# A chunked recurrence on one Trainium2 core: chunks of 96 tokens against chunks of 16 and 64, with matmuls laid on quarters of the array

**Profiler page.** How to read it: one execution, slowest core, us unless ns; L and a number is a source line. 1 busy time by engine, 2 the same in 40 slices (tenths; PEclk the granted TensorE clock), 3 DMA queues, 4 the chain that set the end, 5 groups by cost and what they waited for, 6 DMA issues and landing times.

```text
span 1867.7 us, 33803 instructions
## 1 busy us (share of the span) xinstructions
PE 1769.7 (95%) x13927; PEld 1651.2 (88%) x13927; DVE 1155.5 (62%) x1839; ACT 879.5 (47%) x1555; POOL 400.6 (21%) x423
## 2 busy tenths in 40 slices
PE   7779999999999689899999999999999878999998
PEld 7766899999999568799996999999999865599998
DVE  7964577658664668725433766657665588566653
ACT  6464554554444465354452544444444433554442
POOL 1502211121111326444330311111111212021100
PEclk9885899999999779999996999999999986599999
DMA  7530365655555224200000455555555421045553
GB/s 243 159 102 1 102 191 182 194 178 170 172 179 180 78 91 124 69 1 2 2 2 23 141 175 178 182 160 180 173 178 182 144 68 35 1 147 171 179 181 113
DMA packets 67688, 235.08 MB, mean 126 GB/s; under 512 B 8272, under 2 KB 11472, under 8 KB 67536
## 3 DMA queue, kind: packets, MB, share of 16 engines
q1 hardware_dynamic: 66096, 231.29, 39.1%
q10 hardware_dynamic: 1440, 1.63, 0.4%
HBM read 230.80 MB, written 1.05 MB: 124 GB/s over the span
## 4 chain that ended last, share of the span: by engine, by line
PE 84%; DVE 11%; ACT 2%; issue 1%; POOL 1%; DMA 0%; DVEq 0%; POOLq 0%; ACTq 0%
PE ps L362 81%; PE ps L370 3%; DVE w_lo L1520 2%; DVE xraw L1517 1%; DVE cacc L1517 1%; DVE rT L1511 0%; DVE wk L2153 0%; DVE t L2150 0%; POOL QI L2326 0%; ACT w_hi L978 0%; DVE xs_lo L1520 0%; DVE hn L1517 0%; DVE sR L1517 0%; DVE kkT L1517 0%; DMA h<-x_dram 0%
## 5 line engine op out<-in xcount | busy, mean ns | idle before, releaser
L1520 DVE TENSOR_TENSOR w_lo<-w_raw,w_hi 128x1024 fp32r<-128x1024 f32 x434 | 594.2, 1373 | 75.6 <-ACT w_hi L978 75.5
L978 ACT ACTIVATE w_hi<-w_raw 128x1024 fp32r<-128x1024 f32 x434 | 455.9, 1052 | 209.3 <-PE ps L362 192.7
L362 PE MATMUL ps<-x_hi,w_hi 128*128 128x272 f32 (+1 forms) x1800 | 528.8, 294 | 12.1 <-DVE w_lo L1520 11.8
L362 PE MATMUL ps<-x_hi,w_lo 128*128 128x272 f32 (+1 forms) x1800 | 524.1, 291 | 0.0
L362 PE MATMUL ps<-x_lo,w_hi 128*128 128x272 f32 (+1 forms) x1800 | 522.0, 290 | 0.0
L362 PEld LDWEIGHTS ps<-x_hi,w_hi 128*128 128x128 f32 x1800 | 344.6, 191 | 18.3 <-DVE w_lo L1520 12.4
L362 PEld LDWEIGHTS ps<-x_lo,w_hi 128*128 128x128 f32 x1800 | 344.9, 192 | 0.4
L362 PEld LDWEIGHTS ps<-x_hi,w_lo 128*128 128x128 f32 x1800 | 344.0, 191 | 0.0
L362 PE MATMUL ps<-f_prod_hi,w_lo 128*128 128x272 f32 (+1 forms) x880 | 252.5, 287 | 0.0
L362 PE MATMUL ps<-f_prod_hi,w_hi 128*128 128x272 f32 (+1 forms) x880 | 252.5, 287 | 0.0
L362 PE MATMUL ps<-f_prod_lo,w_hi 128*128 128x272 f32 (+1 forms) x880 | 251.9, 286 | 0.0
(11 more groups left out here) (387 smaller groups left out, 2857.9 us busy)
## 6 DMA issues: line engine op xcount, KB each, us to landing
w_raw<-w_dram SPq DMA_DIRECT2D x434, 512.0 KB, 3.8
h<-x_dram SPq DMA_DIRECT2D x4, 256.0 KB, 5.4
out_dram<-h SPq DMA_DIRECT2D x1, 1024.0 KB, 4.6
cs<-consts_dram SPq DMA_DIRECT2D x1, 704.0 KB, 7.6
cs<-consts_dram SPq DMA_DIRECT2D x1, 436.0 KB, 9.4
cs<-consts_dram ACTq DMA_DIRECT2D x1, 432.0 KB, 3.3
cs<-consts_dram SPq DMA_DIRECT2D x1, 384.0 KB, 3.1
Xc<-kcT ACTq DMA_DIRECT2D x2, 128.0 KB, 6.5
```

Source lines behind the costliest of these rows:

```text
L362: self.late, self.marked = self.e.matmul(o, a, b, start=start, stop=stop), False
L978: return self.e.activation(o, a, ACT.Copy, scale=scale)
L1520: return self.e.tensor_tensor(o, a, hi.bitcast(F32), ALU.subtract)
```

**Old kernel.**

| what | value |
|---|---|
| median of 3 runs | 1869.42 us (1869.22 to 1869.62) |
| profiled execution | 1869.55 us, span 1867.7 us |
| TensorE busy (MATMUL / weight load) | 95% / 88% of the span |
| VectorE, ScalarE, GpSimd busy | 62%, 47%, 21% |
| chain that ended last, by engine | PE 84%, DVE 11%, ACT 2% |
| mean granted TensorE clock | 0.925 of full speed |

**Computes.**

```python
def wkv7_scan(r, w, k, v, a, b):
    ...
    def step(S, inp):
        r_t, w_t, k_t, v_t, a_t, b_t = inp
        sa = jnp.einsum("bhij,bhj->bhi", S, a_t)
        S = S * w_t[:, :, None, :] + sa[..., None] * b_t[:, :, None, :] + v_t[..., None] * k_t[:, :, None, :]
        y = jnp.einsum("bhij,bhj->bhi", S, r_t)
        return S, y
    S0 = jnp.zeros((B, H, N, N), jnp.float32)
    _, ys = lax.scan(step, S0, xs)
    return jnp.moveaxis(ys, 0, 1).astype(r.dtype)

def rwkv7_time_mix(...):
    ...
    decay = jnp.exp(-jnp.exp(w_log.astype(jnp.float32)))
    ...
    y = wkv7_scan(rh, decay.reshape(B, T, H, N), kh, vh, -kk, kk * ah)
    ...
    return ((yn + bonus) * g) @ w_o
```

**Change tried.** The 272 tokens are cut into one chunk of 16 and four of 64; the 64s are taken in two groups of two. Every matrix is then 64 by 64 or smaller, and each of the 16 heads is given a row half and a column half of TensorE's array: `kb` says which of two PSUM banks, `hf` which half holds the head, and for half of the heads (`hf ^ kb`) input and output halves are crossed, so that four consecutive matmuls address the four quarters of the array. The inverse needs three levels for 16 tokens and five for 64. It keeps both the inverse and its transpose (`T`, `S`) and forms both new terms by matmuls (`lg`, `lt`) in place of a transpose per level. ScalarE copies `lt`'s result to SBUF and GpSimd adds it to `S`; VectorE masks `X` and adds to `T`. The transposes to token-major form are now matmuls with a unit matrix. The order of the three groups is written out by hand, with the next group's inverse between the steps of the state. The chunk offsets of the cumulative decay, the masks and the buffers are changed to match.

```diff
@@ constants @@
+R0 = (0, 16, 80, 144, 208)
+RN = (16, 64, 64, 64, 64)
+NR = 5
+GROUPS = ((0,), (1, 2), (3, 4))
-LEVELS = (2, 4, 8, 16, 32, 64)
+LEVELS = (2, 4, 8, 16, 32)
+STEPS = [3, 5, 5]
+HEADS = [(j, kb, hf) for j in range(4) for kb in range(2) for hf in range(2)]
@@ class Tensor @@
-    def gram(self, c, quad, source, tag):
-        m, t0, n = self.m, C0[c], CS[c]
-        hf, k0 = quad // 2, (quad % 2) * 4
-        rows = slice(64 * hf, 64 * hf + 64)
-        for pair in range(2):
-            b = self.open(tag, c, quad, pair)
-            for k in range(2):
-                kk = k0 + 2 * pair + k
-                for z, rr in enumerate((m.kkT, m.rT)):
-                    self.mm(b[0:n, (2 * k + z) * n:(2 * k + z) * n + n], source[rows, kk, t0:t0 + n],
-                            rr[rows, kk, t0:t0 + n], True, True)
-            self.close(tag, c, quad, pair)
...
-        for li in range(6):
-            for quad in range(4):
-                b = self.open("lx", c, li, quad)
-                self.e.wait_ge(*self.on("LT", c, li, quad))
-                self.e.wait_ge(*self.on("Dm", c, li, quad))
-                for k in range(4):
-                    hh = quad * 4 + k
-                    self.mm(b[0:n, k * n:k * n + n], m.LT[0:C, hh, 0:n], m.Dm[0:C, hh, 0:n], True, True)
-                self.close("lx", c, li, quad)
-            for quad in range(4):
-                b = self.open("ld", c, li, quad)
-                self.e.wait_ge(*self.on("Xb", c, li, quad))
-                for k in range(4):
-                    hh = quad * 4 + k
-                    self.mm(b[0:n, k * n:k * n + n], m.Xb[0:C, hh, 0:n], m.DT[0:C, hh, 0:n], True, True)
-                self.close("ld", c, li, quad)
-                if li < 5 and quad >= 2:
-                    self.turn(c, quad - 2, li + 1)
-            if li < 5:
-                self.turn(c, 2, li + 1)
-                self.turn(c, 3, li + 1)
...
+    def gram(self, g, i, source, tag):
+        m, c = self.m, GROUPS[g][i]
+        n, t0 = RN[c], R0[c]
+        b = [self.open(tag, g, i, kb) for kb in range(2)]
+        for j, kb, hf in HEADS:
+            rows, o = slice(64 * hf, 64 * hf + 64), 64 * (hf ^ kb)
+            self.mm(b[kb][o:o + n, j * 2 * n:(j + 1) * 2 * n], source[rows, 4 * kb + j, t0:t0 + n],
+                    m.KR_[rows, 4 * kb + j, :, t0:t0 + n], True, True)
         for kb in range(2):
+            self.close(tag, g, i, kb)
+    def lower_gram(self, g):
+        m = self.m
+        b = [self.open("g2", g, kb) for kb in range(2)]
+        for i, c in enumerate(GROUPS[g]):
+            n, t0 = RN[c], R0[c]
+            for j, kb, hf in HEADS:
+                rows, o, at = slice(64 * hf, 64 * hf + 64), 64 * (hf ^ kb), (4 * i + j) * n
+                self.mm(b[kb][o:o + n, at:at + n], m.kkT[rows, 4 * kb + j, t0:t0 + n], m.aT[rows, 4 * kb + j, t0:t0 + n],
+                        True, True)
+        for kb in range(2):
+            self.close("g2", g, kb)
+    def heads(self, g):
+        n = RN[GROUPS[g][0]]
+        for i in range(len(GROUPS[g])):
+            for j, kb, hf in HEADS:
+                x, s = 64 * (hf ^ kb), 64 * hf
+                yield i, j, kb, (4 * i + j) * n, slice(x, x + n), slice(s, s + n)
...
+    def step_x(self, g, li):
+        m, n = self.m, RN[GROUPS[g][0]]
+        b = [self.open("lx", g, li, kb) for kb in range(2)]
+        for kb in range(2):
+            self.e.wait_ge(*self.on("T" if li else "Ti", g, li, kb))
+        if li == 0:
+            self.e.wait_ge(*self.on("ga", g, len(GROUPS[g]) - 1, 1))
+        for i, j, kb, at, x, s in self.heads(g):
+            self.mm(b[kb][s, at:at + n], self.upper(g, i, j, kb, x, 0), self.matrix(m.Tm, g, kb, at, x), True, True)
+        for kb in range(2):
+            self.close("lx", g, li, kb)
+    def step_t(self, g, li):
+        m, n = self.m, RN[GROUPS[g][0]]
+        for kb in range(2):
+            self.e.wait_ge(*self.on("X", g, li, kb))
+            self.e.wait_ge(*self.on("S" if li else "S0", g, li, kb))
+        if li + 1 < STEPS[g]:
+            b = [self.open("lg", g, li, kb) for kb in range(2)]
+            for i, j, kb, at, x, s in self.heads(g):
+                self.mm(b[kb][x, at:at + n], self.matrix(m.Sm, g, kb, at, s), self.matrix(m.Xm, g, kb, at, s), True, True)
+            for kb in range(2):
+                self.close("lg", g, li, kb)
+        b = [self.open("lt", g, li, kb) for kb in range(2)]
+        for i, j, kb, at, x, s in self.heads(g):
+            self.mm(b[kb][s, at:at + n], self.matrix(m.Xm, g, kb, at, s), self.matrix(m.Sm, g, kb, at, s), True, True)
+        for kb in range(2):
+            self.close("lt", g, li, kb)
+    def tokens(self, g, z):
+        m = self.m
+        b = [self.open("tok", g, z, kb) for kb in range(2)]
+        source = (m.kkT, m.aT, m.kT, m.vT)[z]
+        for i, c in enumerate(GROUPS[g]):
+            n, t0 = RN[c], R0[c]
+            for j, kb, hf in HEADS:
+                rows, o = slice(64 * hf, 64 * hf + 64), 64 * (hf if z == 0 else hf ^ kb)
+                self.mm(b[kb][o:o + n, (4 * i + j) * 64:(4 * i + j) * 64 + 64], source[rows, 4 * kb + j, t0:t0 + n],
+                        m.con(2, "unit", 64)[rows, :], True, True)
+        for kb in range(2):
+            self.close("tok", g, z, kb)
...
+    def updates(self, g, i):
+        m, c = self.m, GROUPS[g][i]
+        n, t0 = RN[c], R0[c]
+        M = v3(m.M[c % 2][:, :], 8)
+        b = [self.banks.ap("u", g, kb) for kb in range(2)]
+        for kb in range(2):
+            self.e.wait_ge(*self.on("AkV", g, kb))
+        for i_, j, kb, at, x, s in self.heads(g):
+            if i_ == i:
+                o = (4 * i + j) * 64
+                self.mm(b[kb][x, o:o + 64], self.matrix(m.Sm, g, kb, at, s), self.wide(m.AkV[g], g, i, j, kb, s), j == 0,
+                        c == 0 and j == 3)
+        if c:
+            for kb in range(2):
+                self.e.wait_ge(*self.on("M", c, kb))
+                self.e.wait_ge(*self.on("W1T", g, kb))
+            for i_, j, kb, at, x, s in self.heads(g):
+                if i_ == i:
+                    o, d = (4 * i + j) * 64, slice(s.start, s.start + 64)
+                    self.mm(b[kb][x, o:o + 64], self.matrix(m.Tm, g, kb, at, d), M[d, 4 * kb + j, :], False, j == 3)
+        self.done("u_", g, i)
+        if i + 1 == len(GROUPS[g]):
+            for kb in range(2):
+                self.close("u", g, kb)
+        if c:
+            self.e.wait_ge(*self.on("mm", "y_in", g, i))
+            for i_, j, kb, at, x, s in self.heads(g):
+                if i_ == i:
+                    d = slice(s.start, s.start + 64)
+                    self.mm(self.banks.ap("y", g, kb)[d, at:at + n], M[d, 4 * kb + j, :], m.rT[d, 4 * kb + j, t0:t0 + n], False,
+                            False)
+            self.done("y_state", g, i)
+    def outwards(self, g, i):
+        m, c = self.m, GROUPS[g][i]
+        n = RN[c]
+        self.e.wait_ge(*self.on("Uv", g, i))
+        self.e.wait_ge(*self.on("Ua", g, i))
+        if c + 1 < NR:
+            b = [self.open("ms", c, kb) for kb in range(2)]
+            for z in range(2):
+                for i_, j, kb, at, x, s in self.heads(g):
+                    if i_ == i:
+                        o = s.start
+                        k, u = (m.tok[2], m.tok[3]) if z == 0 else (m.tok[1], m.U)
+                        self.mm(b[kb][o:o + 64, j * 64:j * 64 + 64], self.wide(k, g, i, j, kb, x), self.wide(u, g, i, j, kb, x),
+                                z == 0 and j == 0, z == 1 and j == 3)
+            for kb in range(2):
+                self.close("ms", c, kb)
+        if c:
+            self.e.wait_ge(*self.on("mm", "y_state", g, i))
+        for i_, j, kb, at, x, s in self.heads(g):
+            if i_ == i:
+                o = s.start
+                self.mm(self.banks.ap("y", g, kb)[o:o + 64, at:at + n], self.wide(m.U, g, i, j, kb, x),
+                        self.upper(g, i, j, kb, x, 1), False, i + 1 == len(GROUPS[g]) and j == 3)
+        if i + 1 < len(GROUPS[g]):
+            self.done("y_in", g, i + 1)
         else:
+            for kb in range(2):
+                self.close("y", g, kb)
+    def recurrence(self):
+        m = self.m
+        self.lower_gram(1)
+        self.gram(1, 0, m.aT, "ga")
+        self.gram(1, 1, m.aT, "ga")
+        self.lower_gram(0)
+        self.gram(0, 0, m.aT, "ga")
+        self.turn(1)
+        self.step_x(1, 0)
+        self.turn(0)
+        self.step_x(0, 0)
+        self.step_t(1, 0)
+        self.step_t(0, 0)
+        self.step_x(1, 1)
+        self.tokens(0, 0)
+        self.step_x(0, 1)
+        self.step_t(1, 1)
+        self.step_t(0, 1)
+        self.tokens(0, 3)
+        self.step_x(1, 2)
+        self.gram(0, 0, m.kT, "gk")
+        self.step_x(0, 2)
+        self.step_t(1, 2)
+        self.step_t(0, 2)
+        self.tokens(0, 1)
+        self.tokens(0, 2)
...
+        self.step_t(2, 3)
+        self.tokens(2, 0)
+        self.step_x(2, 4)
```

(308 more changed lines are left out.)

277 lines of the change are left out of this document (42 added, 235 removed).

**Forecast.** TensorE was taken to bound the recurrence (207 us): 104 us of matmuls and 20 us of uncovered waits make about 125 us, a gain of about 80 us, so 1,790 us, in a range of 1,762 to 1,836 us.

**Outcome.** The kernel now needs 3.6% less time.

| | before | after |
|---|---|---|
| median, four runs each | 1869.52 us (1869.22 to 1876.86) | 1803.06 us (1801.75 to 1806.08) |
| span of the profiled execution | 1867.7 us | 1804.3 us |
| the recurrence in the profile | 777.3 to 984.9: 207.6 us | 778.3 to 921.5: 143.2 us |
| mean granted TensorE clock | 0.925 | 0.911 |

The ratio is 0.9638 (95% interval 0.9611 to 0.9664): 66.5 us faster. The recurrence alone is 64.4 us shorter and the span 63.4 us, so in these two executions all that lies outside it moved by only about 1 us.

What follows compares the result with a forecast made beforehand.

Steps and rivals of the forecast that it cites:

- The matmul term: TensorE in the recurrence: about 2,320 smaller matmuls at 45 ns each, 104 us, 84 to 167 at the ends.
- the 20 us of waits: Recurrence: uncovered TensorE waits on other engines' passes, in the first group's inverse levels and the last group's state, 20 us.
- The rival with the lower clock: Recurrence: gaps and quarter-size matmuls halve the granted clock, 104 us become 209, time about 1,890 us; chance of slower 0.06.

**Why the prediction was right, and where its terms were off.**

The recurrence was forecast to shrink from 207 to about 125 us and the kernel to take 1,790 us, in a range of 1,762 to 1,836. It took 1803.06 us, with the recurrence at 143.2 us.

- **The main cause of the gain: neighbouring 64 by 64 matmuls run at once on different quarters of the array.** With the same matmuls, instructions and waits, but four in a row on the same quarter, the kernel took 1854.6 us; interleaved it took 1803.1 and before the change 1869.5. So at least 51.5 of the 66.5 us are interleaving (runs of four still overlap where the quarter changes), and the smaller products and the missing transposes by themselves are worth at most about 15 us. A 64 by 64 matmul took 29 ns on four quarters, 58 ns on two, 72 ns four in a row on one, against 170 to 180 ns for the 96 by 96 one. The Trainium skill, TensorE: Matmul & The Clock Gate, Part 3: Packing small matmuls — row/col tiling, says that matmuls on different tile positions run concurrently in the array. The trace agrees: 64 records start within 0.94 us when the quarter changes each time, and within 2.30 us when it changes every fourth matmul.
- **The matmul term was right, in part by luck.** Forecast were 2,320 matmuls at 45 ns, between 36 (four quarters twice as good as two halves) and 72, together 104 us; the trace has 4,640 records, two each, and 108.8 us of busy TensorE, 46.9 ns. That is a mean over four-quarter products, the products that still use two quarters, and stretches at a lower clock: the four-quarter product itself, at 29 ns, is below the 36 taken as the best.
- **The term that failed is the 20 us of waits, in size and in cause.** It measured 34.4 us (143.2 - 108.8), which is 14 of the 18 us by which the recurrence was longer than forecast. The forecast blamed VectorE's, ScalarE's and GpSimd's passes between the products. Their durations were right (0.69, 0.60, 1.27 us), yet the matmuls' waits on them add up to about 9.5 us, and moving the transposed term's add from ScalarE and GpSimd to VectorE gained 3 us at the median (1800.06 us), with ranges that overlap.
- **What stands in its place: TensorE runs out of instructions.** The forecast priced matmuls by array time and never counted instructions. An fp32 matmul is four of them here (two weight loads and two matmul records), and 2,320 make 9,280. Gaps that end by "issue" (nothing in the profile was being waited for) take 23.4 of the 34.4 us. At full clock they come every 126 matmul records, in the middle of equal matmuls, most of them 0.5 to 1.9 us long; and all 24 end 1.19 to 1.47 us after a 16 KB instruction packet landed, the size of 256 instructions of 64 bytes. Such packets come every 3.87 us, and the 64 fp32 matmuls of one take only 1.9 to 3.0 us at 29 to 47 ns. With two quarters in place of four, TensorE was busy 36.3 us longer and the recurrence only 12.9 us, for the "issue" gaps shrank from 23.4 to 4.1 us; with 4,096 more instructions it took 56 us longer, at a block every 3.76 us. The kernel before needed a block only every 9.4 us and had no such gap. The Trainium skill, Runtime: NRT & Kernel Launch, section Instruction fetch mechanics, gives refills in 16 KiB blocks of 256 instructions and calls the cost of crossing a block's end mostly hidden. The trace agrees on the block; hidden the crossing was in the kernel before, which idled 2.4 us in its whole recurrence, but not after, with 23.4 us of gaps.
- **The rival with the lower clock came true in part, and the gaps hid much of its cost.** The clock fell to 0.74 to 0.83 between 780 and 840 us, where TensorE was busy for 72 to 88%. These are mixes of the two levels, 1.2 and 2.4 GHz; at 1.2 GHz a product of 64 records lasted 1.98 us in place of 1.15. Yet the stretches at 0.74 ran 663 and 581 records in 20 us and those at 1.00 right after ran 737 and 641, which is no half speed: the instruction packets came some 3.7 us apart at either level, and much of the slower matmul time lies where the gaps were. What the clock costs the recurrence in all was not isolated.

Open: that fewer instructions for the same work would give the rest back was not tried, and why a next block is not fetched sooner no run shows. The run with more instructions raised busy time too, so it supports the supply of instructions but doesn't measure it alone. Nor is it shown how much of the engines' waits would come forward if the gaps were gone.

**What to carry to other kernels.**

Small matmuls gain from lying on different quarters of the array only if neighbours in program order lie on different ones: let the quarter change with every matmul, and cross half of the heads if input and output halves would otherwise coincide. Once a matmul is down to some 30 ns, count instructions beside array time: here a block of 256 took a round of about 3.7 us to come, so that going from two quarters to four, which cut TensorE's busy time by 36 us, was worth only 12. A gap on "issue" in the middle of equal instructions, at a fixed number of instructions and a fixed time after an instruction packet landed, is the sign of it; shortening a chain through the other engines gained only 3 us here, within the scatter of the runs.

**What the runs showed that was not expected.**

- TensorE's instruction blocks kept a mean spacing of 3.76 to 3.87 us whether they held 64 by 64 products alone or many 16 by 16 ones too, and TensorE went on a nearly constant 1.2 to 1.5 us after a block had landed.
- Four matmuls in a row on one quarter, then the next quarter, cost 36 ns a record, against 29 ns for two quarters alternating; 16 by 16 corners all on one spot of the array added 81 ns a matmul, more than the 72 ns of the full 64 by 64 product in runs of four.
- The granted clock fell to 0.74 inside the recurrence, with TensorE busy for 72 to 88%, where it had stayed at 1.00 with TensorE busy for over 98% before.
